# A mixture-of-experts model on one core: expert numbers earlier, down weights in 8192-byte rows, identity products in waits, last stages by halves of the tokens

### What is the reference?

```python
def moe_swiglu(xn, w_router, w_gate, w_up, w_down):
    ...
    def expert_block(args):
        xb, e = args
        hb = jax.nn.silu(xb @ w_gate[e]) * (xb @ w_up[e])
        return hb @ w_down[e]
    ...

def per_layer_embedding(h, p_i, ln_g, w_proj, w_gate):
    g = jax.nn.sigmoid(rmsnorm(h, ln_g) @ w_gate)
    return g * (p_i @ w_proj)

def reference(...):
    h = x
    for i in range(DEPTH):
        hn = rmsnorm(h, ln_mix[i])
        if i % 2 == 0:
            h = h + diff_attention(hn, ...)
            h = h + swiglu(rmsnorm(h, ln_ffn[i]), ffn_w_gate[j], ffn_w_up[j], ffn_w_down[j])
        else:
            h = h + recurrent_block(hn, ...)
            h = h + moe_swiglu(rmsnorm(h, ln_ffn[i]), moe_w_router[j], moe_w_gate[j],
                               moe_w_up[j], moe_w_down[j])
        h = h + per_layer_embedding(h, p[i], ln_ple[i], ple_w_proj[i], ple_w_gate[i])
    return rmsnorm(h, ln_final)
```

### What was edited?

- `number_experts()`, which writes `ctl`, is cut out of `number_items()` and called as piece 3 of `routed`, in place of being at the end of piece 5.
- The down weights of layer 0 and of all items are loaded so that a partition holds two neighbouring rows of 4096 B (8192 B in one piece). The hidden values are transposed with every second column to match, and a half item frees the units of a down step two at a time.
- `keep_warm(b, n)` issues n products of the identity with itself into a bank that nobody reads, at seven places where TensorE has a wait.
- A half item's gather for the next item, and the turning of the embedding's input, stand inside its fourth step; its results are weighed by VectorE before the next item's weights are split, and by ScalarE after one unit is split instead of two.
- The embeddings, their sums and the final norm go by halves of the tokens, with token half 0 done by ScalarE and half 1 by VectorE; the last scatter stands inside the projection of the embedding.

```diff
@@ -131,6 +131,7 @@
     PAIR_STEPS = 2 * WIDE
     post_unit = {"pp": [U0], "pg0": [U0 + 1, U0 + 2], "pg1": [U0 + 3, U0 + 4]}
     scatter_banks = (2, 6, 3, 7)
+    gate_banks, embedding_banks, turned_banks = [(4, 5, 6, 7), (2, 3, 6, 7)], [((0, 1), (2, 3)), ((0, 1), (4, 5))], (0, 2)
 
     tiles = [(qb, h0, nh) for half in (0, 4) for qb, h0, nh in ((0, half, 4), (1, half, 2), (1, half + 2, 2))]
 
@@ -142,6 +143,13 @@
 
     def rows(w, r0, n):
         return w[r0:r0 + n, :].rearrange("(k p) n -> p k n", p=P)
+
+    def row_pairs(w, r0, n):
+
+        return w[r0:r0 + n, :].rearrange("(b p i) n -> p b i n", p=P, i=2)
+
+    def every_second(block):
+        return block.rearrange("p (n i) -> p i n", i=2)
 
     source = {}
     for c in range(2):
@@ -154,11 +162,12 @@
         source[f"pg{c}"] = columns(ple_w_gate[0], c * CHUNK, CHUNK)
     source["pp"] = rows(ple_w_proj[0], 0, DP)
     FSTEPS = -(-FF // CHUNK)
+    pair_rows = [f"d{j}" for j in range(FSTEPS)]
     fwidth = [min(CHUNK, FF - j * CHUNK) for j in range(FSTEPS)]
     for j, w in enumerate(fwidth):
         source[f"g{j}"] = columns(ffn_w_gate[0], j * CHUNK, w)
         source[f"u{j}"] = columns(ffn_w_up[0], j * CHUNK, w)
-        source[f"d{j}"] = rows(ffn_w_down[0], j * CHUNK, w)
+        source[f"d{j}"] = row_pairs(ffn_w_down[0], j * CHUNK, w)
 
     with ExitStack() as ctx:
...
@@ -330,6 +341,10 @@
                         sp.dma_start(dst, w[0, 4 * c:4 * c + 4].rearrange("n c d -> c n d")).then_inc(landed[s][0], 16)
                     return
                 src = source[name]
+                if name in pair_rows:
+                    for i in range(len(unit_of[name])):
+                        load_unit(s, i, src[:, i].rearrange("p i n -> p (i n)").unsqueeze(1))
+                    return
                 k = src.shape[1] // len(unit_of[name])
                 for i in range(len(unit_of[name])):
                     if name == "o1":
@@ -363,9 +378,8 @@
                         if kind == "d":
 
                             r = step * 2 * CHUNK
-                            both = moe_w_down[0][one, r:r + 2 * w, :].rearrange("e (c r) n -> (e c) r n", c=2)
-                            b = (2 * q + half) * P
-                            src = both[:, b:b + P, :].rearrange("c p n -> p c n")
+                            r += half * w + q * 2 * P
+                            src = moe_w_down[0][one, r:r + 2 * P, :].rearrange("e (p i) n -> p e (i n)", i=2)
                         else:
                             m = moe_w_gate if kind == "g" else moe_w_up
                             n = UNIT // (2 * w)
...
@@ -619,7 +636,14 @@
             pe.transpose(bank(7, 0, 2 * KD), rows_in[0:2 * KD, :], ident[0:2 * KD, 0:2 * KD]).then_inc(prm_psum, 1)
             pe.wait_ge(x_in, 16)
             pe.wait_ge(x_in1, 16)
-            turn(res, lambda half: None, 0, xT_psum)
+            turn(res, lambda half: None, range(4), xT_psum)
+
+            def keep_warm(b, n):
+
+                for i in range(n):
+                    pe.matmul(bank(b, 0, P), ident[:], ident[:], start=True, stop=True)
+
+            keep_warm(6, 14)
 
             def turn_rows():
...
@@ -769,10 +793,16 @@
             down(FSTEPS - 1, unit_of, 0, hTh, hTl, TB, dense_acc, FSTEPS, fwidth)
 
 
-            embedding(0, unit_of, 0, 2, added(4))
-
-
-            turn(xn, lambda half: pe.wait_ge(xn_ready, TB * (half + 1)), 4, xT_psum)
+            pe.wait_ge(pTh_ready, 1)
+            pe.wait_ge(pTl_ready, 1)
+            project(unit_of["pp"], 0, "rows", D, pTh[0], pTl[0], TB, embedding_banks[0], KP)
+            turn(res, added(4), gate_banks[0], xT_psum)
+            embedding_gates(0, unit_of, 0, 2)
+
+
+            pe.wait_ge(gate_ready, 2)
+            keep_warm(4, 20)
+            turn(xn, lambda half: (pe.wait_ge(xn_ready, half + 1), pe.wait_ge(first_xn_ready, half + 1)), range(4, 8), xT_psum)
             transposed_project("x0", [bank(c, 0, SEQ) for c in range(4)], fresh=normed(3))
             transposed_project("x1", [bank(4 + c, 0, SEQ) for c in range(4)])
...
+            keep_warm(0, 14)
             for c in range(2):
 
                 project(unit_of[f"ro{c}"], 0, "rows", D, xh[:, 4 * c:4 * c + 4, :], xl[:, 4 * c:4 * c + 4, :], TB,
                         [[0, 2], [1, 3]], 4, first=(c == 0), last=(c == 1), fresh=(zh_ready, zl_ready, 2 * c, 2))
...
+            keep_warm(1, 10)
             pe.wait_ge(chosen, 1)
             pe.wait_ge(tri_ready, 1)
...
@@ -902,10 +934,10 @@
                     if p == 1:
                         turn_sel(it)
                     pe.wait_ge(hid_ready, done + (p + 1))
-                    for j in range(2 * w // P):
-
-                        at = 2 * (j % (w // P)) + j // (w // P)
-                        tr = pe.transpose(bank(banks[0][at // 4], (at % 4) * P, P), m_hid[:, j * P:(j + 1) * P], ident[:])
+                    for at in range(2 * w // P):
+                        c = (at // 2 % 2) * w + (at // 4) * 2 * P
+                        tr = pe.transpose(bank(banks[0][at // 4], (at % 4) * P, P),
+                                          every_second(m_hid[:, c:c + 2 * P])[:, at % 2, :], ident[:])
                     tr.then_inc(hT_psum, 1)
                 gather(it + 1, HALF)
...
@@ -940,22 +972,27 @@
                         mm.then_inc(unit_used, 1)
 
                 def down_half(p):
-                    blocks = half_width[p] // P
-                    for i, u in enumerate(moe_unit["d", p]):
-                        w_in = landed_unit(u)
-                        for n in range(2):
-                            for t in range(2):
-                                mm = pe.matmul(ps[t * HALF:(t + 1) * HALF, moe_acc[0][n], :],
-                                               hT_half[:, i, t * HALF:(t + 1) * HALF],
-                                               w_in[:, t * D + n * BANK:t * D + (n + 1) * BANK],
-                                               start=(p == 0 and i == 0), stop=(p == WIDE - 1 and i == blocks - 1))
-                        mm.then_inc(unit_used, 1)
+                    units = moe_unit["d", p]
+                    for q in range(len(units) // 2):
+                        w_in = [landed_unit(u) for u in units[2 * q:2 * q + 2]]
+                        for i in range(2):
+                            for n in range(2):
+                                for t in range(2):
+                                    mm = pe.matmul(ps[t * HALF:(t + 1) * HALF, moe_acc[0][n], :],
+                                                   hT_half[:, 2 * q + i, t * HALF:(t + 1) * HALF],
+                                                   w_in[t][:, i * D + n * BANK:i * D + (n + 1) * BANK],
+                                                   start=(p == 0 and q == 0 and i == 0),
+                                                   stop=(p == WIDE - 1 and q == len(units) // 2 - 1 and i == 1))
+                        mm.then_inc(unit_used, 2)
 
                 for p in range(WIDE):
                     b = p % 2
                     pe.wait_ge(hid_ready, done + p)
                     hidden("g", p, b, fresh=(p == 0))
                     pe.wait_ge(hTh_ready, done + p)
+                    if p == WIDE - 1:
+                        gather(it + 1)
+                        turn_embedding(1, turned_banks[1])
                     hidden("u", p, 1 - b)
                     if p:
                         down_half(p - 1)
@@ -965,12 +1002,13 @@
                         turn_sel(it)
                     pe.wait_ge(hid_ready, done + (p + 1))
                     for c in range(half_width[p] // P):
-                        tr = pe.transpose(bank(b, c * P, P), h_half[:, c * P:(c + 1) * P], ident[:])
+                        pair = every_second(h_half[:, (c // 2) * 2 * P:(c // 2 + 1) * 2 * P])
+                        tr = pe.transpose(bank(b, c * P, P), pair[:, c % 2, :], ident[:])
                     tr.then_inc(hT_psum, 1)
-                gather(it + 1)
                 pe.wait_ge(hTh_ready, done + WIDE)
                 down_half(WIDE - 1)
 
+            keep_warm(1, 14)
             gather(0)
             full_item(0)
             half_item(0)
@@ -982,16 +1020,18 @@
                 half_item(pair)
             items = 2 * pairs
 
+            base = U_ITEM * pairs
             pe.wait_ge(gh_ready, 2 * items + 2)
             pe.wait_ge(gl_ready, 2 * pairs + 2)
-            turn_embedding(1, 1)
-            scatter(items)
-
-
-            n_added = 4 * items + 16
-
-            pe.wait_ge(res_added, n_added + 2)
-            embedding(1, post_unit, U_ITEM * pairs, 5, added(n_added))
+            pe.wait_ge(pTh_ready, pairs + 1)
+            pe.wait_ge(pTl_ready, pairs + 1)
+            last_added = added(4 * items + 16)
+            project(post_unit["pp"], base, "rows", D, tokens(pTh[1], 0), tokens(pTl[1], 0), 1, embedding_banks[1][:1], KP,
+                    between={(0, 0): lambda: scatter(items)}, done=first_embedding_done)
```

(158 more changed lines are left out.)

105 lines of the change are left out of this document (50 added, 55 removed).

### What does the profiler show before the change?

How to read it: one execution, slowest core, us unless ns; L and a number is a source line. 1 busy time by engine, 2 the same in 40 slices (tenths; PEclk the granted TensorE clock), 3 DMA queues, 4 the chain that set the end, 5 groups by cost and what they waited for, 6 DMA issues and landing times.

```text
span 1421.8 us, 17035 instructions
## 1 busy us (share of the span) xinstructions
PE 1317.3 (93%) x6440; PEld 945.1 (66%) x6440; DVE 789.0 (55%) x782; ACT 679.8 (48%) x760; POOL 23.8 (2%) x26
## 2 busy tenths in 40 slices
PE   7998999999897799999899999899999989999976
PEld 6775788888796677763368873367873367883345
DVE  5564654545688688840078851078861058871035
ACT  5465633444586566630067740066750056760025
POOL 2100000000010000000000000000000000000000
PEclk9998999999998899999999999999999999999988
DMA  9510954442563489599999999999999999999960
GB/s 352 215 59 31 390 179 154 142 170 92 183 237 124 152 303 337 208 409 409 402 409 409 402 408 409 402 408 409 402 409 409 403 408 409 402 410 403 403 265 30
DMA packets 137611, 432.23 MB, mean 304 GB/s; under 512 B 7233, under 2 KB 11954, under 8 KB 137538
## 3 DMA queue, kind: packets, MB, share of 16 engines
q1 hardware_dynamic: 136658, 430.09, 78.4%
q10 hardware_dynamic: 720, 1.06, 0.2%
q0 software_dynamic: 160, 0.03, 0.0%
HBM read 430.11 MB, written 1.05 MB: 303 GB/s over the span
## 4 chain that ended last, share of the span: by engine, by line
PE 77%; DMA 9%; DVE 7%; ACT 4%; issue 2%; SPq 1%; POOL 0%; DVEq 0%; ACTq 0%
PE ps L507 18%; PE ps L497 18%; PE ps L499 17%; PE ps L937 12%; DMA raw<-in_moe_w_gate 4%; PE ps L948 2%; DMA raw<-in_moe_w_up 2%; DVE w_lo L1524 2%; DMA raw<-in_ple_w_gate 2%; PE ps L862 1%; PE ps L844 1%; PE ps L908 1%; PE ps L657 1%; SPq L316 1%; DMA raw<-in_moe_w_down 1%
## 5 line engine op out<-in xcount | busy, mean ns | idle before, releaser
L1524 DVE TENSOR_TENSOR w_lo<-raw,w_hi 128x2048 fp32r<-128x2048 f32 x170 | 382.3, 2286 | 25.4 <-ACT w_hi L1023 12.4
L1023 ACT ACTIVATE w_hi<-raw 128x2048 fp32r<-128x2048 f32 x171 | 326.0, 1918 | 101.0 <-PE ps L507 92.7
L497 PE MATMUL ps<-w_hi,xh 128*128 128x512 f32 (+1 forms) x864 | 341.4, 397 | 24.7 <-DVE xl L1529 7.0
L499 PE MATMUL ps<-w_hi,xl 128*128 128x512 f32 (+1 forms) x864 | 337.7, 392 | 0.0
L507 PE MATMUL ps<-w_lo,xh 128*128 128x512 f32 (+1 forms) x864 | 224.2, 391 | 8.6 <-DVE w_lo L1524 8.0
L497 PEld LDWEIGHTS ps<-w_hi,xh 128*128 128x128 f32 x864 | 165.8, 192 | 63.5 <-issue 24.6
L937 PE MATMUL ps<-raw,region 128*64 128x512 f32 (+1 forms) x1024 | 198.2, 541 | 6.5 <-DMA raw<-in_moe_w_up 4.5
L1513 DVE TENSOR_TENSOR w_lo<-raw,w_hi 128x2048 fp32r<-128x2048 f32 (+1 forms) x68 | 154.8, 2280 | 70.4 <-PE ps L507 51.1
L507 PEld LDWEIGHTS ps<-w_lo,xh 128*128 128x128 f32 x864 | 158.9, 189 | 49.4 <-DVE w_lo L1524 15.8
L499 PEld LDWEIGHTS ps<-w_hi,xl 128*128 128x128 f32 x864 | 166.0, 192 | 33.0
L1012 ACT ACTIVATE w_hi<-raw 128x2048 fp32r<-128x2048 f32 (+1 forms) x68 | 128.4, 1896 | 68.8 <-PE ps L507 63.5
(11 more groups left out here) (297 smaller groups left out, 1017.1 us busy)
## 6 DMA issues: line engine op xcount, KB each, us to landing
raw<-in_moe_w_gate SPq DMA_DIRECT2D x112, 1024.0 KB, 18.0
raw<-in_moe_w_up SPq DMA_DIRECT2D x112, 1024.0 KB, 17.9
raw<-in_moe_w_down SPq DMA_DIRECT2D x112, 1024.0 KB, 17.0
raw<-in_ffn_w_gate SPq DMA_DIRECT2D x11, 1024.0 KB, 7.4
raw<-in_ffn_w_up SPq DMA_DIRECT2D x11, 1024.0 KB, 7.4
raw<-in_ffn_w_down SPq DMA_DIRECT2D x11, 1024.0 KB, 7.1
raw<-in_ple_w_gate SPq DMA_DIRECT2D x8, 1024.0 KB, 10.6
raw<-in_attn_wk SPq DMA_DIRECT2D x4, 1024.0 KB, 12.1
```

The costliest lines, as they stand in the source:

```text
L497: pe.matmul(b, a_hi[:, k, t * P:(t + 1) * P], hi(u, off, w), start=(first and k == 0), stop=False, skip_group_check=True)
L499: pe.matmul(b, a_lo[:, k, t * P:(t + 1) * P], hi(u, off, w), start=False, stop=False, skip_group_check=True)
L1023: act.activation(w_hi[:, (U0 + u) % HI_RING, :], raw[:, s, off:off + UNIT], ACT.Copy).then_inc(hi_done, 1)
L1524: dve.tensor_tensor(w_lo[:, (U0 + u) % LO_RING, :], raw[:, s, off:off + UNIT], w_hi[:, (U0 + u) % HI_RING, :].bitcast(F32), ALU.subtract). ...
```

### How fast was the old version?

| | |
|---|---|
| median of 3 runs | 1424.24 us (1422.96 to 1424.26) |
| profiled execution, its own time | 1423.56 us |
| its span | 1421.8 us |
| PE busy | 1317.3 us (93%) |
| PE weight load busy | 945.1 us (66%) |
| DVE busy | 789.0 us (55%) |
| ACT busy | 679.8 us (48%) |
| moved by DMA | 432.23 MB, mean 304 GB/s |
| median from issue to landing, expert gate / up / down unit | 18.0 / 17.9 / 17.0 us |

### Did it help?

The kernel now needs 1.5% less time.

The changed kernel took 1403.12 us (median of 4 runs, 1401.02 to 1406.47) against 1424.03 us (1422.96 to 1424.26): ratio 0.9851, 95% interval 0.9839 to 0.9864. That is 21.2 us faster by the ratio, clearly faster, but a little over half of the 36 us that were forecast and just outside the range of 1376 to 1402. The profiled execution took 1406.47 us, the longest of its four; its span is 1404.7 us, with TensorE busy for 1331.4 us (95%) and DMA at a mean of 308 GB/s.

A forecast was written before the change was run, and what follows sets the result against it. The weight stream, full at about 410 GB/s from about 600 us, was taken as the bound; 15 (numbering) + 5 (rows) + 6 (ahead of the items) + 10 (end) = 36 us gave 1388 us, 8 times in 10 within 1376 to 1402.

The forecast's parts named there:

- The stream is the bound: From about 600 us until the last weights land, full DMA engines at about 410 GB/s limit the kernel while TensorE waits.
- Numbering the experts earlier: `ctl` written some 35 us sooner, ahead of the queue's 19.9 us wait for it; 15 us gained, lasting to the end.
- Rows of 8192 B: Down units, a third of the bytes, 2 to 3% quicker if pieces have a fixed cost: 8 us possible, 5 taken.
- The feared slowing of the down units to 350 GB/s: Slower case, chance 0.02: rearranged down rows fall from 410 GB/s, 50 us more against 31 gained elsewhere, about 1443 us.
- the discount for a port at its limit: On the down rows: a port already at its limit would give nothing, so 5 us was taken instead of 8.
- Ahead of the items: Identity products at the start and before the recurrent output, together with the first embedding by halves: 6 us.
- The identity products: Some ten products at the start and sixteen before the recurrent output, each saving 0.2 us of half clock.
- The embedding of layer 0 by halves of the tokens: The first embedding by halves, counted together with the identity products within the 6 us ahead of the items.
- The end: Last scatter and what follows: 3 us from one fewer weight ahead, 4 from the clock, 3 from token halves; 10 us.
- The last scatter: At the end: one fewer embedding weight ahead of it gives 3 us, and leaving the half clock 4 us.
- The part behind the last product: The last 11 us behind TensorE, shortened by 3 us through the halves of the tokens.

### Why the forecast of 36 us came out as 21

The change is worth 21.2 us (1403.12 against 1424.03 us, ratio 0.9851). It is faster because the weight stream that bounds the experts stands still for less time and moves its down rows faster, and because the work behind the last weight got about 11 us shorter. The main reason that it is not more: seven slots of two 1 MB units limit how far the stream may run ahead, and this took back most of the time won by numbering the experts earlier, 5.6 us where 15 were counted. The second reason is the 6 us counted ahead of the items, which came to nothing. Point by point:

**The stream is the bound: right.** From the second item on the DMA engines were full at about 410 GB/s, and making only the pieces of the down rows bigger, with as many products for TensorE, took the kernel from 1424.35 to 1415.11 us.

**Numbering the experts earlier, forecast 15 us: the mechanism was right, the size wrong by a factor of almost three.** With the numbering moved and nothing else the kernel took 1418.54 against 1424.35 us, 5.6 us. The forecast took the idle of the DMA engines, some 17 us of a full stream, for the loss, and took off only a little for units that come free late. But an idle DMA engine is a loss only as far as its buffers cannot make it up. Seven slots hold 14 units, so whoever starts on time fills them while item 0 still computes and then has to stop; the late starter goes on through the same time at full rate. Before, the stream ran at 410 GB/s from 600 to 645 us and so caught up; with the numbering moved it had only 345 GB/s from 600 to 615 us and 305 from 615 to 630 us, as item 0 held units and TensorE gathered for item 1 without freeing any. The earlier stream stood still too, some 4 us between 580 and 600 us (321 GB/s), and its lead of 12.8 us at 600 us was 4.8 us at 645 us: by then most of the stall had been made good in the kernel before. That it is the number of slots that sets this is read from the queue's waits; a kernel with more slots was not run. This is what the forecast should have worked out: not how long the stream stands, but how many units ahead it is when the half item begins to free them.

**Rows of 8192 B, forecast 5 us of a possible 8: right in kind, too low by the times.** With the bigger rows and nothing else the kernel was 9.7 us faster (7.5 to 11.8 by the interval); the one run of it that was profiled gained 6.6 us. The feared slowing of the down units to 350 GB/s did not come: one and the same stretch moved 415 to 418 GB/s with them and 409 with 4096-byte rows, and the stretch with 2048-byte rows 391. A fixed cost for each piece, read from the last two, fits, and its 8 us lie inside the interval; the discount for a port at its limit was not earned. The Trainium skill's page "DMA: Bandwidth & Descriptors", section Specifications, puts the ceiling of the ports at 435 GB/s and full rate at pieces of 512 B and up. The ceiling agrees with these runs, in which no stretch of 20 us passed 418; the second does not, since 2048, 4096 and 8192 B gave three different rates, and the measurement decides.

**Ahead of the items, forecast 6 us: this step failed.** It gave nothing: the kernel before with the identity products and layer 0's embedding by halves, and nothing else changed, took 1423.42 against 1423.87 us. The identity products were counted at 5 us (26 products at 0.2 us). Taken out of the changed kernel they cost 3.4 us, with intervals that touch, and taken out of the kernel with only these two parts 4.1 us, clear of noise. That this is near 5 is partly luck: they were counted at the start and at the recurrent output, but the traces of the changed kernel with and without them are level from 344 us to the gather of item 0, and the gain is there, 3.84 us for that gather instead of 6.78. The traces of the other pair have 3.0 us ahead of 344 us and 1.5 at that gather, and 1.3 lost between layer 0's gates and the recurrent block.

The embedding of layer 0 by halves of the tokens, from which a gain of about 1 us was counted, costs 3.8 us alone (1428.21 against 1423.87 us, ratio 1.0027, 1.0018 to 1.0037). One token half has half the products for each weight unit, so in the second gate projection the low part of the second unit is wanted 4.5 us after the start instead of 9.1, while ScalarE and VectorE are busy with the sigmoid and the sums and can't split it sooner. TensorE waits 2.6 us for it and starts again at the half clock: four products in 2.02 us instead of 0.92, then 0.43 instead of 0.23 each. The gates end 4.5 us later by this, and the shorter wait for the norm (4.7 instead of 6.1 us) gives back only 1.4. Splitting a stage to start its tail earlier needs its weights earlier too, and that was not looked at. It is not the whole story: with the gates of layer 0 computed for both halves together again, the wait for the low part is gone, but the stage up to the recurrent block gets only 1.4 us shorter (43.6 instead of 45.1 us; 39.9 in the kernel before), and the kernel took 1400.91 against 1403.12 us, with overlapping intervals. What is left stands behind the gates: the first product of the recurrent block comes 2.1 us later than in the kernel before, as ScalarE takes the sigmoid of the second half only behind the squares of the first and splits a weight unit ahead of the norm's high part, and the products from there to the low part take 5.9 us instead of 4.2, more than half of them at the half clock. The page "TensorE: Matmul & The Clock Gate", Part 1, of the Trainium skill says that the slow clock is the default and that activity releases it; the trace agrees with those 0.43 us.

One gain at the start was there and did not last in the profiled run. With identity products the first unit's low products began 1.4 us sooner (17.59 against 19.02 us), but at 111 us the two kernels were level again: from 100 to 110 us the changed one had a granted clock of 0.83, the one before 1.00. Such differences come with the run: at the same low products of layer 0, up to which they run the same work, two profiled kernels stood at 341.92 and 344.33 us. So a mark of one trace against that of another is sure to 2 us or so, and the times of whole kernels decide.

**The end, forecast 10 us: right.** 11.6 us in the profiled runs: 46.6 us from the last weight byte to the end before, 35.0 after. The end was not changed alone, but the kernels with only the numbering or only the rows changed, which keep the old end, had 45.5 and 44.9 us left (weights in at about 1371.2 and 1370.3 us), so 10 to 11.6 us is the safer figure. The last scatter no longer waits until a second embedding weight unit has landed and is split, and starts 10.5 us sooner, of which the stream gave 5.5; so this is worth 5 us, where 3 were forecast. It runs at the full clock (2.11 instead of 3.79 us), with a part of the embedding's projection in front of it; without identity products anywhere it took 2.11 us too. The part behind the last product, forecast to lose 3 of its 11 us, lost 1.5 (from 11.1 to 9.6 us).

**The parts do not add up, and why they don't is settled only in part.** Numbering 5.6, rows 9.7, head 0.3 and the end 11.6 make 27 us, the change gives 21. A part is counted twice: the profiled run before had 1.1 and 1.7 us more behind its last byte than those with the numbering and the rows alone. Two losses can be seen as well. The stream that is both earlier and faster seems to run out of slots more often: it fell to 326 GB/s for 5 us at 1275, and with the bigger rows alone to 304 GB/s at 1065 us. And since the numbering no longer holds it, the stream follows item 0 directly. The numbering alone had the stream 5 us ahead of the kernel before; in the changed kernel item 0 ended 5.6 us later than before (its last gather at 622.09 against 616.47 us), and at 640 us both had moved the same 133 MB. How large the second is in the median run stays open, since 1.1 of the 5.6 us were there at 344 us, within the spread of the runs. The gather inside a half item's last step was not tried apart.

### What carries over to other kernels?

When a transfer queue stands idle, count the loss in units of lead, not in microseconds of idleness: follow both cases to the point where the buffers are full or the consumer starts to free them, and take the difference there. Before splitting a stage by tokens so that its tail can start sooner, check that its weights are prepared early enough for the half that comes first; here a wait of 2.6 us and the half clock behind it cost 4.5 us, and the earlier tail gave 1.4. Before reading a gain off two traces, check that they are level at the last place that the edit leaves alone. A stream at its bound still gained from bigger contiguous pieces here, and it costs one experiment to know.

### What was not expected of the hardware?

Pieces of 8192 B are faster than pieces of 4096 B in a stream that is already full: 415 to 418 GB/s against 409 in the same stretch, and 391 in the stretch that has 2048-byte pieces. In the whole it was 9.7 us for 117 MB of down weights. And a wait of 2.6 us in the middle of dense work was followed by about 3.5 us at half the clock (366.8 to 370.3 us, granted 1.2 instead of 2.4 GHz by the length of the products).
